# First attention of a two-block layer: the second half of each gate tile moved behind the next turn

**Profiler page.** The page is one execution under the profiler, slowest core; times in us unless marked ns, Lnnn a source line. Parts: engine busy times, 40 slices in busy tenths (PEclk is TensorE's granted clock), DMA queues, the critical chain, the costliest instruction groups (busy, mean ns, idle before and its releaser), DMA issues.

```text
span 1432.0 us, 20445 instructions
## 1 busy us (share of the span) xinstructions
PE 1365.6 (95%) x7304; PEld 1106.4 (77%) x7304; DVE 704.3 (49%) x1119; ACT 433.4 (30%) x842; POOL 896.5 (63%) x1042
## 2 busy tenths in 40 slices
PE   7999999899999999999899999898989999999996
PEld 5877777678888887888778886658767888888884
DVE  7788766734444445113578874595552111211113
ACT  4344444422212122111345444434423111111111
POOL 6856644377777777776466753414366776777772
PEclk9999999999999999999999999999999999999999
DMA  5321211133223222322121111000022323232321
GB/s 197 112 80 63 100 59 60 45 103 106 103 88 103 91 100 88 103 94 97 45 77 57 58 48 60 15 1 3 26 92 74 104 101 100 91 102 88 103 88 59
DMA packets 31883, 113.84 MB, mean 79 GB/s; under 512 B 3536, under 2 KB 3920, under 8 KB 31696
## 3 DMA queue, kind: packets, MB, share of 16 engines
q1 hardware_dynamic: 31680, 112.85, 23.5%
q10 hardware_dynamic: 144, 0.18, 0.0%
HBM read 110.92 MB, written 2.10 MB: 79 GB/s over the span
## 4 chain that ended last, share of the span: by engine, by line
PE 86%; DVE 8%; ACT 4%; issue 2%; DMA 0%; DVEq 0%; SPq 0%; ACTq 0%
PE ps L1068 41%; PE ps L1282 19%; PE ps L1419 6%; ACT arena L578 3%; PE ps L1087 2%; PE ps L1101 2%; PE ps L1302 2%; PE ps L1393 1%; PE ps L1122 1%; PE ps L1223 1%; DVE arena L1751 1%; PE ps L1374 1%; PE ps L1185 1%; PE ps L1527 1%; PE ps L1528 1%
## 5 line engine op out<-in xcount | busy, mean ns | idle before, releaser
L491 POOL TENSOR_TENSOR w_lo<-raw,w_hi 128x256 fp32r<-128x256 f32 (+1 forms) x804 | 646.5, 834 | 41.9 <-ACT w_hi L578 25.8
L483 POOL TENSOR_SCALAR w_hi<-raw 128x1024 fp32r<-128x1024 f32 (+1 forms) x188 | 202.3, 1076 | 396.4 <-issue 350.9
L1068 PE MATMUL ps<-h_hi,w_hi 128*128 128x512 f32 x928 | 368.4, 397 | 2.6 <-DVE arena L2401 2.2
L1068 PE MATMUL ps<-h_lo,w_hi 128*128 128x512 f32 x928 | 361.7, 390 | 0.0
L1068 PE MATMUL ps<-h_hi,w_lo 128*128 128x512 f32 x928 | 361.4, 389 | 0.0
L1068 PEld LDWEIGHTS ps<-h_hi,w_hi 128*128 128x128 f32 x928 | 174.2, 188 | 48.6 <-issue 10.3
L1068 PEld LDWEIGHTS ps<-h_lo,w_hi 128*128 128x128 f32 x928 | 174.2, 188 | 38.1 <-issue 2.8
L1068 PEld LDWEIGHTS ps<-h_hi,w_lo 128*128 128x128 f32 x928 | 174.2, 188 | 36.8
L578 ACT ACTIVATE arena<-ps 128x512 f32<-128x512 f32 (+6 forms) x199 | 95.1, 511 | 238.3 <-PE ps L1122 64.4
L578 ACT ACTIVATE arena<-arena 128x512 f32<-128x512 f32 (+6 forms) x192 | 102.0, 535 | 194.4 <-DVE arena L2401 132.6
L1282 PE MATMUL ps<-g_hi,w_hi 128*128 128x512 f32 x400 | 155.7, 389 | 0.9 <-DVE arena L2012 0.9
(11 more groups left out here) (284 smaller groups left out, 1818.3 us busy)
## 6 DMA issues: line engine op xcount, KB each, us to landing
raw<-in_w_stream SPq DMA_DIRECT2D x204, 512.0 KB, 3.4
out<-xT SPq DMA_DIRECT2D x8, 256.0 KB, 2.1
xT<-in_x_t SPq DMA_DIRECT2D x1, 1056.0 KB, 7.9
xT<-in_x_t SPq DMA_DIRECT2D x1, 792.0 KB, 5.8
C<-in_cst SPq DMA_DIRECT2D x1, 576.0 KB, 9.6
arena<-in_cst SPq DMA_DIRECT2D x1, 528.0 KB, 4.5
xT<-in_x_t SPq DMA_DIRECT2D x1, 264.0 KB, 3.6
arena<-in_pos SPq DMA_DIRECT2D x1, 256.0 KB, 3.9
```

Source lines behind the costliest of these rows:

```text
L483: pool.tensor_scalar(w_hi[j][:, k0:KT, :], raw[j % 2][:, k0:KT, :], 1.0, 1.0, ALU.mult, ALU.mult).then_inc(S["pool_step"], 1)
L491: low = pool.tensor_tensor(w_lo[j][:, k:k + n, :], raw[j % 2][:, k:k + n, :], w_hi[j][:, k:k + n, :], ALU.subtract)
L1068: last = mm(dst[p], w[:, k, :], h[:, k, cols], start=(k == 0 and n == 0), stop=(k == KT - 1 and n == 2))
```

**Old kernel.**

- time, median of 3 runs: 1436.99 us (1435.86 to 1438.23)
- the profiled execution's own time: 1433.9 us, span 1432.0 us
- granted TensorE clock: 0.989
- TensorE (PE) busy: 1365.6 us, 95%
- VectorE (DVE) busy: 704.3 us, 49%
- ScalarE (ACT) busy: 433.4 us, 30%
- GpSimd (POOL) busy: 896.5 us, 63%
- chain that ended last: PE 86%, DVE 8%, ACT 4%, issue 2%

**Task.**

```python
def first_block(x, ...):
    h = rmsnorm(x, attn_norm)
    z = h @ w_in                               # pool input, q, k, v, 2 x 1024 gate columns
    g_pool, g_attn = split(sigmoid(z[..., o4:] + b_gate))
    a = pool_mixer(u_pool, w_pool, pool_scale)
    b = swa_sink_attention(q, k, v, sinks)     # window 128, 16 heads of 64, 2 kv heads
    x = x + (g_pool * a + g_attn * b) @ w_out
    ...

def swa_sink_attention(q, k, v, sinks):
    s = where(mask, q @ k.T, -inf)             # each block of 128 queries sees 256 keys
    m = maximum(max(s), sink)
    p = exp(s - m)
    probs = p / (sum(p) + exp(sink - m))
    return probs @ v
```

**Patch.** The gate tile of step n is cut in two by its steps of k. The first four (k 0 to 3) stay where the tile stood, behind the values of n. The last four (k 4 to 7) move behind the turn of step n+1, ahead of the scores of n+3. So the order of a step becomes: turn, half a gate tile, scores, values, half of the next gate tile. The turn of step 14 has half a tile behind it, that of 15 has none. The instructions of the other engines are unchanged; the tile's completion is still told once, with its last matmul.

```diff
+            def gate_part(i, ks):
+
+                u = U_GATE + i
+                if ks.start == 0:
+                    pe.wait_ge(S["tile_read"], 18 + i - 1)
+                    pe.wait_ge(split_done[u % 4], rounds(u))
+                for k in ks:
+                    for n, (w, h) in enumerate(((w_hi, h_hi5), (w_hi, h_lo5), (w_lo, h_hi5))):
+                        last = mm(ps[:, i % 2, :], w[u % 4][:, k, :], h[:, k, :], start=(k == 0 and n == 0), stop=(k == KT - 1 and n == 2))
+                if ks.stop == KT:
+                    last.then_inc(unit_done[u % 4], 1)
...
             for n in range(16):
                 turn(n)
+                if 1 <= n < 15:
+                    gate_part(n + 1, range(4, 8))
                 if n < 14:
                     scores(n + 2)
                 if n == 0:
                     pe.wait_ge(S["pm_read"], 8)
                 values(n)
                 if n < 14:
-                    gate(n + 2)
+                    gate_part(n + 2, range(0, 4))
```

**Predicted.** The prediction took the step to be bound by the loop through VectorE's masking, maximum and normalising, for which the turn waits. Full steps 8 us, steps 0 to 2 3.5 us and the end 1.5 us made 1437 + 13 = 1450 us, 1443 to 1456.

**After the run.** The edit cost 1.5% of the run time.

| | before | after |
|---|---|---|
| time, median | 1436.42 us (1434.82 to 1438.23) | 1458.24 us (1454.73 to 1459.60) |
| ratio, 95% interval | 1 | 1.0146 (1.0132 to 1.0159) |
| profiled execution's own time, span | 1433.9 us, 1432.0 us | 1457.88 us, 1456.0 us |
| granted TensorE clock | 0.989 | 0.984 |
| PE / DVE / ACT / POOL busy, us | 1365.6 / 704.3 / 433.4 / 896.5 | 1374.8 / 706.7 / 434.6 / 895.6 |

The change makes the kernel 21.8 us slower. The direction was forecast, the size was not: 1450 us, 1443 to 1456, was expected.

A forecast was written before the change was run, and what follows sets the result against it.

The forecast's parts named there:

- the end: End of the stage: the last normalising stands behind the adding of the last gate tile, which ends later; 1.5 us.
- the full step: Steps 3 to 13: scores to turn 5.81, turn 0.72, half tile 2.81 make 9.34 us against 8.60.
- The steps that I had counted as full: Steps 3 to 13, eleven steps, each forecast 0.74 us longer, 8 us together.
- What bounds the step: At the turn: TensorE arrives about 5.1 us after the scores began and waits for VectorE's normalising until 5.81 us.
- The beginning: Steps 0 to 2: less TensorE work and nearly the same VectorE chain; an estimated 3.5 us more.
- The gain on the other side: Values' waits for ScalarE's copy of the turned probabilities, 7.6 us over 12 steps, taken away by half a tile covering it.
- the strongest way to the other side: Shorter VectorE chain or longer TensorE stream: turn never waits, only copy waits go; about 1431 us; faster given chance 0.05.

**Why the prediction had the direction right and the size too small.**

I had forecast 13 us more: 0.74 us in each of eleven full steps (8 us), 3.5 us in the first three steps and 1.5 us at the end. The mechanism was right and its main term, the full step, too small: 9.83 us and not 9.34. The steps that I had counted as full cost 13.4 us instead of 8, and the end 3.5 us instead of 1.5.

**What bounds the step: right.** I forecast that TensorE would reach the turn (the transpose of the probabilities) before VectorE had the probabilities ready, because VectorE takes mask and maximum of the scores just made before it normalises, and only half a gate tile is left to cover both. This is the main cause of the measured outcome. In the changed kernel the turn waits 17.7 us over 15 steps; with VectorE's two tasks swapped and nothing else, that wait is 2.4 us and the kernel takes 1439.65 us instead of 1458.24, while the same swap in the kernel before gives 1440.68 us, no gain (1.0029 of before, which took 1437.22 us beside these runs). With three quarters of the tile left ahead of the turn instead of half, the kernel takes 1438.80 us.

**The full step: the failed term.** I put it at 9.34 us: 1.18 us from scores to mask, 4.63 us of VectorE, 0.72 us of turn, 2.81 us of half tile. It is 9.84 us in the step looked at: 1.18, 4.95 (230.43 to 235.38), 0.06 from its end to the turn, 0.72, and 2.93 us. The largest miss is VectorE's chain, which I took over with its length of before. In it an operation on 128x4 elements with both inputs in SBUF takes 0.49 us instead of 0.16. GpSimd begins to split a weight when a gate tile ends. Before, the turn stood between the tile's end and the scores, and GpSimd was done (226.76) before VectorE began that operation (226.91). Now the tile ends right ahead of the scores, GpSimd ends at 233.42, and the operation that began at 232.94 ends with it, at 233.43. With GpSimd's splitting made to wait for the normalising, the operation takes 0.16 us, the full step 9.48 us, and the kernel 1452.59 us. By this a share of 3.4 us of the loss in steps 3 to 13 is the collision. The Trainium skill, "SBUF — State Buffer", section "Who interferes with whom", says that a VectorE instruction with two SBUF inputs contends with a GpSimd instruction that reads SBUF. By its section "Summary: rules for kernel authors" the second one to issue is blocked until the first finishes. The traces agree: the small operation ends 0.01 us after GpSimd's splitting, and the mask, with one input in PSUM, takes 1.23 us beside GpSimd's splitting in both kernels and 1.23 us with GpSimd idle in the run in which the splitting waits.

**Steps counted as full that were not.** I gave each of the steps 3 to 13 the same difference of 0.74 us, 8 us in all; they cost 13.4 us. Besides the collision, step 3 had only 7.61 us before, since its turn and values are still of half size, and takes 9.47 us now: 1.9 us there, where I had counted 0.74. The others cost 1.23 us each (8.60 to 9.83), but for step 6, which had a wait of its own already (10.03 to 10.54).

**The beginning: met, in part by luck.** For steps 0 to 2 I had put 3.5 us; the traces give 3.4. About 1.5 us of that is of a kind that I had not thought of, so without it the estimate would have been too high. Behind a wait of 1.84 us in step 1 the granted clock fell to its lower level of 1.2 GHz, and the half tile there took 4.35 us (157.60 to 161.95) where that of step 2 took 2.89.

**The end: too small.** I had put 1.5 us for the last normalising, which stands behind the adding of the last gate tile. That wait is there, 2.13 us where 0.26 us stood before, so its term was only a little small. But from turn 14 to the output projection the time grew by 3.5 us. What I had left out is the half tile itself, 2.93 us. It covers the values' wait of 1.17 us for ScalarE's copy, and the way from turn 14 to its values takes 3.65 us instead of 1.96. It is taken out of step 0 and so is no new work, but step 0 did not become shorter by as much (7.90 to 7.21 us), since a wait of 1.84 us took its place. From turn 15 to the output projection both kernels take 4.11 us, though the last values took 1.75 us instead of 1.08 at the lower clock.

**The gain on the other side: oversized.** I read the values' waits for ScalarE's copy of the turned probabilities, 7.6 us over 12 steps, as time that the step would get back. It was the wait of the weight loads, which run beside the products; the products themselves got 0.17 us a step (scores to values 1.24 us before, 1.07 us with the copy hidden under the gate's products). The turn gave 0.08 us more, and a tile in two parts cost 0.15 us. So even where the turn does not wait, a full step is only 0.12 to 0.13 us shorter, and with the waits at the stage's end the kernels were 2.4 us (VectorE swapped) and 1.6 us (cut at three quarters) slower than before. The 1431 us that I had named as the strongest way to the other side, with the turn never waiting, was not to be had in either of them.

**What is left open.** Of the 24.0 us between the two spans, 3.6 us lie outside the attention. Ahead of it (2.2 us) TensorE's stream is the same in both. Near 129 us it waits 1.9 us for VectorE in all six traces. Behind this wait the granted clock was 0.70 in 128 to 133 us in the changed kernel and 1.00 before, and from there to turn 0 the changed kernel took 20.4 us instead of 18.8. The lower clock came there in the three kernels with the tile cut in half, and not in the one with the cut at three quarters nor in the two with whole tiles. One trace of each doesn't show whether the cut or chance decides it. Behind the attention one more stretch at a lower clock (0.91 in 1105 to 1125 us, 1.00 in the stretch of before that answers to it) goes with the 1.4 us; its share was not worked out. Whether these come with the change at all was not tried.

**What to carry to other kernels.**

Before moving work on one engine, draw the loop that closes through the others: work taken out of the place between a producer and its consumer shortens nothing, it shortens what covers the chain between them, and the step becomes the length of that chain. An operation's time in such a chain depends on what runs beside it in that moment, so a shift of 0.6 us against GpSimd can make a small VectorE operation three times as long; look up each operation of the chain at its new place beside the other engine's. And a wait told for the weight loads isn't yet a wait of the products: take its worth from the distance of the products' starts.

**What the runs showed of the hardware.**

- A VectorE operation on 128x4 elements with two SBUF inputs took 0.16 us alone and 0.49 us when it began 0.48 us before the end of GpSimd's splitting. In steps 0 and 1 of the kernel before, where GpSimd works almost without a pause, four such small operations took 0.65 to 0.96 us. The normalising of 128x1024 took 1.22 us alone and 1.64 us beside the splitting.
- The granted clock of TensorE fell to the lower of its two levels, 1.2 GHz, behind waits of 1.2 to 2.1 us with little matmul work between them. One such place is step 1 of the changed kernel, behind a wait of 1.84 us, where the products stand 0.43 us apart and then 0.23:

```profile
157.11 0.69 PE L1122 MATMUL ps<-masks,arena_r 128*128 128x128 f32 x4 [1.84 <-DVE arena L1935]
158.15 0.63 PE L1202 MATMUL ps<-h_lo,w_hi 128*128 128x512 f32 x1
158.58 0.63 PE L1202 MATMUL ps<-h_hi,w_lo 128*128 128x512 f32 x1
```

- The last two steps are another: there the clock fell in all four kernels with a cut gate tile, and not in the two with whole tiles, which wait 1.17, 0.26, 1.18 and 0.97 us there. But a wait of this length doesn't always bring it. The wait of 1.92 to 1.95 us near 129 us, the same in all six kernels, was followed by the lower clock in three of the traces, and a wait of 2.20 us in step 1 of the kernel before with VectorE swapped was not (1.00 in 155 to 165 us). The stretches at the stage's end, by the windows view (busy time and count of PE, PEld, DVE, ACT and POOL, then the granted clock, DMA share and GB/s), of the kernel after, the kernel before, and the one with the cut at three quarters:

```profile
285.00:302.00 17.00, 13.39 (x67) 9.69 (x66) 14.12 (x21) 6.86 (x14) 5.72 (x5) 0.90 0.13 45
```

```profile
266.00:282.00 16.00, 12.26 (x66) 8.86 (x65) 15.59 (x22) 8.38 (x14) 5.55 (x5) 1.00 0.10 34
```

```profile
272.00:280.00 8.00, 6.75 (x22) 4.51 (x21) 7.83 (x12) 4.24 (x7) 2.04 (x2) 0.57 0.21 66
```

- Going from a 128x512 product to the scores' 64-row products costs 0.32 us from start to start, against 0.23 us from one such product to the next. With the cut at three quarters a tile's two parts took 5.77 us together, and a whole tile 5.62 us, so a cut has a price of its own of 0.15 us, of which the turn ahead of the second part gave 0.08 us back (0.64 us instead of 0.72).
